# Spread VectorE work of the retention and GLA blocks, earlier GLA heads, state products in pairs, and attention read-outs on ScalarE

## The diff under test

It does five things.

- In the first two blocks the retention norm no longer runs beside the MoBA heads on VectorE, but in six steps at units 49, 50, 52, 53, 54 and 55; the multiplication by the gain and the addition of the bias become two steps. The transposes of its output stand at unit 58 instead of 57.
- The waits behind the two decay stages of GLA are 3 and 5 units instead of 4 and 6, so the four heads begin two units sooner.
- The six products of queries with states of one GLA head are issued behind both intra products, in three pairs; the two of a pair write different halves of the output partitions.
- The chunks that hold attention queries, keys and values (named "head" now) are read out of PSUM by ScalarE, not VectorE.
- The squares and rotations of the queries are spread over GLA heads 1 to 3 and units 45 and 47; ScalarE's key squares stand at unit 41. Query tiles 2 and 3 are transposed behind score 1 of GQA instead of at unit 46.

The counts of signals follow; they are cut here.

```diff
@@ -166,7 +166,7 @@
         return [Chunk(ln, name, weight, tag, k_tiles, c, COLS, c) for c in (0, COLS)]
 
     ra = Chunk(ln, "ra", "w_in_2", "x", KD, RA_F, 2 * GLA_R + BESIDE_RA, at2(AQ))
-    heads = [Chunk(ln, "p", "w_in_2", "x", KD, c, min(COLS, G_A - c), at2(c)) for c in range(AQ + BESIDE_RA, G_A, COLS)]
+    heads = [Chunk(ln, "head", "w_in_2", "x", KD, c, min(COLS, G_A - c), at2(c)) for c in range(AQ + BESIDE_RA, G_A, COLS)]
     gates = [Chunk(ln, "gate", "w_in_2", "x", KD, c, COLS, at2(c)) for c in range(G_A, IN2_COLS, COLS)]
     glu = []
     for c in range(0, FFN, COLS):
...
...
@@ -509,13 +509,14 @@
 
 KV_BANKS = (((0, 0), (0, 2)), ((0, 1), (1, 3)), ((1, 2),), ((1, 1),))
 
-PLAIN_TURNS, DECAY_UNITS = 12, (4, 6)
-LAST_INTER = ((0, 2), (1, 2))
+PLAIN_TURNS, DECAY_UNITS = 12, (3, 5)
+INTER_PAIRS = (((0, 1), (1, 0)), ((2, 0), (1, 1)), ((2, 1), (3, 0)))
 
 MLA_START, BEHIND_TURNS = 20, 1
 MLA_UNITS = [1, 2, 2, 1, 2, 1, 1, 2, 1, 0]
 RET_UNITS = [0, 1, 1, 1, 0]
 MOBA_UNITS = [1, 1, 1, 1, 1, 1, 1, 1, 1, 1]
+RET_OUT, RET_TURN = (49, 50, 52, 53, 54, 55), 58
@@ -734,7 +735,7 @@
         half = lambda a, h: a[MOBA_D * (h % 2):MOBA_D * (h % 2 + 1), h // 2, :]
         softmax_heads("moba", MOBA_H, lambda h: half(L.qT, h), lambda h: half(L.kT, h),
                       lambda t, h: L.proj[:, t, MV + h * MOBA_D:MV + (h + 1) * MOBA_D], MOBA_UNITS)
-        s.to(57)
+        s.to(RET_TURN)
         pe.wait_ge(*n.next("rows_ready"))
         turn_half("ret", 0, lambda t, k: L.y[:, t, COLS + k * P:COLS + (k + 1) * P])
         merged = lambda t, k: L.proj[:, t, G_MLA + k * P:G_MLA + (k + 1) * P]
@@ -834,14 +835,14 @@
             emptied(("gla", "s", h))
             pe.wait_ge(*n.next("states_ready"))
             def out(b):
+                o = [L.mix[:, b, t * GLA_V:(t + 1) * GLA_V] for t in range(NT)]
                 for t in range(NT):
-                    o = L.mix[:, b, t * GLA_V:(t + 1) * GLA_V]
-                    yield nc.tensor.matmul(o, L.seenT[:, h % 2, 0, t, :], gv(slice(0, P), t), start=True, stop=False)
-                    inter = [(c, d, i) for c in (2 * t, 2 * t + 1) for d, i in ((0, c - 1), (1, 2 - c)) if i >= 0]
-                    for m, (c, d, i) in enumerate(inter):
+                    yield nc.tensor.matmul(o[t], L.seenT[:, h % 2, 0, t, :], gv(slice(0, P), t), start=(t == 0), stop=False, skip_group_check=True)
+                for two in INTER_PAIRS:
+                    for c, d in two:
                         r = GLA_CHUNK * (c % 2)
-                        yield nc.tensor.matmul(o[r:r + GLA_CHUNK], L.qT[:, 4 * d + h, c * GLA_CHUNK:(c + 1) * GLA_CHUNK],
-                                               L.states[:, d, i, :], start=False, stop=(m in LAST_INTER[t]))
+                        yield nc.tensor.matmul(o[c // 2][r:r + GLA_CHUNK], L.qT[:, 4 * d + h, c * GLA_CHUNK:(c + 1) * GLA_CHUNK],
+                                               L.states[:, d, 2 - c if d else c - 1, :], start=False, stop=(two == INTER_PAIRS[-1]), skip_group_check=True)
             fill(("gla", "o", h), out)
             s.on(1)
@@ -849,14 +850,19 @@
             gla_head(h)
         s.to(46)
         pe.wait_ge(*n.next("rows_ready"))
-        for j in range(4):
-            turn(("gqa", "q", j), lambda t, k: L.proj[:, t, at2(AQ) + k * P:at2(AQ) + (k + 1) * P], (2 * j, 2 * j + 1))
+        def turn_queries(g, among=(0, 1, 2, 3)):
+            for j in (2 * g, 2 * g + 1):
+                turn(("gqa", "q", j), lambda t, k: L.proj[:, t, at2(AQ) + k * P:at2(AQ) + (k + 1) * P], (2 * j, 2 * j + 1), among=among)
+        turn_queries(0)
         turn(("gqa", "k", 0), lambda t, k: L.proj[:, t, at2(AK) + k * P:at2(AK) + (k + 1) * P], (0, 1))
         s.to(48)
-        for j in range(4):
+        for j in range(2):
             emptied(("gqa", "q", j))
         emptied(("gqa", "k", 0))
         for h in range(AQ_H + 2):
+            if h == 4:
+                for j in (2, 3):
+                    emptied(("gqa", "q", j))
             if h < AQ_H:
                 kv = h // (AQ_H // AKV_H)
                 fill(("gqa", "s", h), lambda b: [nc.tensor.matmul(L.mix[:, b, t * TOK:(t + 1) * TOK], L.qT[:, h, t * P:(t + 1) * P],
@@ -879,6 +885,9 @@
                 pe.wait_ge(*n.next("rows_ready", NT))
                 turn_half("attn", 0, y_tile, (0, 1, 2))
             s.on(1 if 1 <= h <= AQ_H else 0)
+            if h == 1:
+                pe.wait_ge(*n.next("rows_ready"))
+                turn_queries(1, (0, 1, 2))
             if h in (2, 5):
                 pe.wait_ge(*n.next("rows_ready"))
                 turn_half("gla", h // 3, y_tile, (0, 1, 2))
@@ -1177,10 +1186,10 @@
         return L.acc[:, 2 * c.pair:2 * c.pair + 2, :]
 
     def after(c):
-        if c.name == "gate" or c.name == "silu" and ln < LAYERS:
+        if c.name == "gate" or c.name == "silu" and ln < LAYERS or c.name == "head":
             act.wait_ge(*n.at("unit_used", c.final + 1))
             for t in range(NT):
-                last = nc.scalar.activation(L.proj[:, t, c.to:c.to + COLS], pair(c)[:, t],
+                last = nc.scalar.activation(L.proj[:, t, c.to:c.to + c.n], pair(c)[:, t, 0:c.n],
                                             ACT.Sigmoid if c.name == "gate" and ln < LAYERS and G_MOBA <= c.to < G_RET else ACT.Identity,
                                             scale=L.small[:, PRE + t:PRE + t + 1])
             last.then_inc(*n.up(f"pair{c.pair}_drained"))
@@ -1348,22 +1357,22 @@
                 for t in range(NT) for h in range(AQ_H, AQ_H + AKV_H)]
         for h in range(GLA_H):
             s.on(2)
-            if h == GLA_H - 1:
-                c = next(c for c in L.plan.chunks if c.ln == ln and c.col + c.n == G_A)
-                act.wait_ge(*n.at(f"pair{c.pair}_drained", c.turn + 1))
-                for var, _, r in keys:
-                    square(r, var, A_D)
             b = filled(("gla", "o", h))
             for t in range(NT):
                 square(L.mix[:, b, t * GLA_V:(t + 1) * GLA_V], VAR_G + 2 * h + t, GLA_V)
             empty(("gla", "o", h), L.y[:, :, h * GLA_V:(h + 1) * GLA_V], 2 * GLA_V)
             s.on(1)
+        s.to(41)
+        c = next(c for c in L.plan.chunks if c.ln == ln and c.col + c.n == G_A)
+        act.wait_ge(*n.at(f"pair{c.pair}_drained", c.turn + 1))
+        for var, _, r in keys:
+            square(r, var, A_D)
         s.to(43)
         act.wait_ge(*n.next("key_roots"))
         for _, inv, r in keys:
             nc.scalar.activation(r, r, ACT.Identity, scale=L.small[:, inv:inv + 1]).then_inc(*n.up("keys_scaled"))
         s.to(46)
-        for j in range(4):
+        for j in range(2):
             empty(("gqa", "q", j), L.qT[:, 2 * j:2 * j + 2, :], 2 * TOK)
         s.to(48)
         for h in range(AQ_H + 2):
@@ -1386,6 +1395,9 @@
                 s.on(1)
             else:
                 s.on(1 if 1 <= h <= AQ_H else 0)
+                if h == 1:
+                    for j in (2, 3):
+                        empty(("gqa", "q", j), L.qT[:, 2 * j:2 * j + 2, :], 2 * TOK)
                 if h in (2, 5):
                     split_half("gla", h // 3, gla_gain(ln))
                 s.on(1 if 1 <= h < AQ_H else 0)
@@ -1710,7 +1722,7 @@
         return last
 
     def read_out(c):
-        if c.name in ("gate", "plain", "ple", "q_up", "kv_up", "silu", "glu_gate") or c.name == "normed" and (c.weight == "w_out_2" or c.to):
+        if c.name in ("gate", "head", "plain", "ple", "q_up", "kv_up", "silu", "glu_gate") or c.name == "normed" and (c.weight == "w_out_2" or c.to):
             return
         dve.wait_ge(*n.at("unit_used", c.final + 1))
         if c.name == "ra":
@@ -1786,10 +1798,11 @@
                 last = v.tensor_scalar(r, r, col(MOMENTS + 2 * i), col(ROOT + i), ALU.subtract, ALU.mult)
             link(last)
         elif step == 3:
-            for i, op in enumerate((ALU.mult, ALU.add)):
-                link(v.tensor_tensor(o, o, spread(L.params[:, i * COLS:(i + 1) * COLS], 1, NT), op))
+            link(v.tensor_tensor(o, o, spread(L.params[:, 0:COLS], 1, NT), ALU.mult))
+        elif step == 4:
+            link(v.tensor_tensor(o, o, spread(L.params[:, COLS:2 * COLS], 1, NT), ALU.add))
             tell("params_free")
-        elif step == 4:
+        elif step == 5:
             dve.wait_ge(*n.next("silu_ready"))
             link(v.tensor_tensor(o, o, proj[:, :, RG:RG + COLS], ALU.mult))
             if ln == LAYERS - 1:
@@ -1878,14 +1891,15 @@
                 drain(v.tensor_copy(y[:, :, COLS + g * 256:COLS + (g + 1) * 256], mix[:, b, :].rearrange("p (t c) -> p t c", t=NT)), key)
         empty(("moba", "k", 1), L.kT[:, 2:4, :], 2 * TOK)
         s.on(BEHIND_TURNS)
-        dve.wait_ge(*n.dma("params_loaded", 2 * (ln + 1)))
-        softmax_heads("moba", MOBA_H, MOBA_D ** -0.5, MOBA_UNITS, lambda h: retention_out(h - 1) if 1 <= h < 5 else None)
+        softmax_heads("moba", MOBA_H, MOBA_D ** -0.5, MOBA_UNITS, lambda h: None)
         if ln == LAYERS - 1:
```

(67 more changed lines are left out.)

## The computation

```python
# first two blocks: retention, behind its output o (4 heads of 128 values)
mu = jnp.mean(o, axis=-1, keepdims=True)
var = jnp.mean(jnp.square(o - mu), axis=-1, keepdims=True)
o = (o - mu) * lax.rsqrt(var + GN_EPS)
o = o.transpose(0, 2, 1, 3).reshape(B, S, RET_V_W) * gn_w.astype(f32) + gn_b.astype(f32)
return jax.nn.silu(g) * o.astype(g.dtype)

# last two blocks: GLA in chunks of 64 tokens (4 heads, 128 keys, 256 values), forward and backward
o_intra = jnp.einsum('nbhij,nbhjv->nbhiv', scores, v)
def step(state, xs):
    qd, ks, vc, lst = xs
    o = jnp.einsum('bhid,bhdv->bhiv', qd, state)
    state = state * jnp.exp(lst[:, :, 0, :])[..., None] + jnp.einsum('bhjd,bhjv->bhdv', ks, vc)
    return state, o

# last two blocks: attention (8 query heads, 2 key/value heads of 128)
q = apply_axial_rope(rms_norm_2(aq.reshape(b, s, ATTN_HEADS, HEAD_DIM), g_q_norm), cos, sin)
k = apply_axial_rope(rms_norm_2(ak.reshape(b, s, ATTN_KV_HEADS, HEAD_DIM), g_k_norm), cos, sin)
v = av.reshape(b, s, ATTN_KV_HEADS, HEAD_DIM)
branch_b = gqa_attention(q, k, v) @ w_o_attn
```

## Where the time went without the edit

| | |
|---|---|
| time, median of 3 | 1869.43 us (1868.44 to 1869.5) |
| profiled execution, its own time | 1869.57 us |
| span of the profile | 1867.7 us |
| PE busy | 1834.3 us (98%) |
| DVE busy | 1200.7 us (64%) |
| ACT busy | 975.9 us (52%) |
| POOL busy | 127.9 us (7%) |
| granted TensorE clock, mean | 0.997 |

### Profiler output for the unedited kernel

The page is one execution under the profiler, slowest core; times in us unless marked ns, Lnnn a source line. Parts: engine busy times, 40 slices in busy tenths (PEclk is TensorE's granted clock), DMA queues, the critical chain, the costliest instruction groups (busy, mean ns, idle before and its releaser), DMA issues.

```text
span 1867.7 us, 24903 instructions
## 1 busy us (share of the span) xinstructions
PE 1834.3 (98%) x9042; PEld 1511.1 (81%) x9042; DVE 1200.7 (64%) x2090; ACT 975.9 (52%) x1559; POOL 127.9 (7%) x52
## 2 busy tenths in 40 slices
PE   8999999999999999999998999999999999999998
PEld 7887888888887888888876888888877778888886
DVE  6767763546767674556768567555676685675556
ACT  5556554444555654444644656444557356464444
POOL 0000018300000008400000000000000000000000
PEclk9999999999999999999999999999999999999999
DMA  7554565556544655555734445656646354455563
GB/s 244 151 147 146 170 191 181 184 189 197 171 136 136 191 181 176 183 176 173 228 112 123 142 154 172 205 152 209 193 147 198 97 147 135 159 181 181 176 212 108
DMA packets 167773, 315.34 MB, mean 169 GB/s; under 512 B 10250, under 2 KB 22748, under 8 KB 167524
## 3 DMA queue, kind: packets, MB, share of 16 engines
q1 hardware_dynamic: 167332, 313.14, 53.7%
q10 hardware_dynamic: 320, 0.60, 0.1%
HBM read 312.65 MB, written 1.05 MB: 168 GB/s over the span
## 4 chain that ended last, share of the span: by engine, by line
PE 91%; DVE 7%; issue 1%; DMA 1%; ACT 1%; ACTq 0%; DVEq 0%
PE acc L578 80%; PE mix L545 4%; DVE lo L1510 1%; PE mix L874 1%; PE mix L862 1%; DMA raw<-in_w_in 1%; PE mix L605 1%; PE mix L625 1%; PE mix L637 1%; PE mix L843 0%; DVE states L1917 0%; PE mix L805 0%; PE mix L888 0%; PE mix L810 0%; PE mix L830 0%
## 5 line engine op out<-in xcount | busy, mean ns | idle before, releaser
L1071 ACT ACTIVATE hi<-raw 128x1024 fp32r<-128x1024 f32 (+2 forms) x600 | 616.2, 1032 | 532.4 <-PE acc L578 501.4
L1510 DVE TENSOR_TENSOR lo<-raw,hi 128x1024 fp32r<-128x1024 f32 (+3 forms) x552 | 646.7, 1187 | 262.1 <-ACT hi L1071 247.2
L578 PE MATMUL acc<-hi,xTh 128*128 128x512 f32 (+3 forms) x1760 | 690.1, 392 | 9.2 <-DVE lo L1510 7.3
L578 PE MATMUL acc<-hi,xTl 128*128 128x512 f32 (+3 forms) x1760 | 673.6, 383 | 0.0
L578 PE MATMUL acc<-lo,xTh 128*128 128x512 f32 (+3 forms) x1760 | 672.5, 382 | 0.0
L578 PEld LDWEIGHTS acc<-hi,xTh 128*128 128x128 f32 x1760 | 332.3, 189 | 83.7 <-issue 21.0
L578 PEld LDWEIGHTS acc<-hi,xTl 128*128 128x128 f32 x1760 | 331.8, 188 | 64.6
L578 PEld LDWEIGHTS acc<-lo,xTh 128*128 128x128 f32 x1760 | 332.6, 189 | 59.0 <-issue 1.0
L1043 POOL TENSOR_TENSOR lo<-raw,hi 128x1024 fp32r<-128x1024 f32 x48 | 127.7, 2687 | 640.2 <-ACT hi L1071 640.1
L578 PE MATMUL acc<-hi,hTh 128*128 128x512 f32 x432 | 168.9, 391 | 0.0
L578 PE MATMUL acc<-hi,hTl 128*128 128x512 f32 x432 | 168.2, 389 | 0.0
(11 more groups left out here) (224 smaller groups left out, 1532.6 us busy)
## 6 DMA issues: line engine op xcount, KB each, us to landing
raw<-in_w_in SPq DMA_DIRECT2D x192, 512.0 KB, 3.7
raw<-in_w_ffn_in SPq DMA_DIRECT2D x80, 512.0 KB, 4.4
raw<-in_w_mlp_up SPq DMA_DIRECT2D x64, 512.0 KB, 3.9
raw<-in_w_mlp_down SPq DMA_DIRECT2D x64, 512.0 KB, 4.6
raw<-in_w_ffn_out SPq DMA_DIRECT2D x44, 512.0 KB, 4.3
raw<-in_w_out SPq DMA_DIRECT2D x32, 512.0 KB, 4.1
raw<-in_w_o_gla SPq DMA_DIRECT2D x16, 512.0 KB, 3.6
raw<-in_w_o_attn SPq DMA_DIRECT2D x16, 512.0 KB, 3.8
```

The lines of the kernel that those rows point to most:

```text
L578: last = nc.tensor.matmul(out, a[:, t * P:(t + 1) * P], w[:, slot, part, 0:c.n], start=(k == 0 and a is ah and w is L.hi), stop=(k == c.k_ ...
L1071: nc.scalar.activation(L.plan.part(L.hi, u), L.plan.part(L.raw, u), ACT.Copy).then_inc(*n.up("hi_ready"))
L1510: v.tensor_tensor(lo, raw, hi.bitcast(F32), ALU.subtract).then_inc(*n.up("low_by_dve"))
```

## Forecast, written ahead of the run

TensorE, busy 98% of the span, was taken as the bound. Gains of 3.7 + 4.3 + 3 + 2 = 13 us, less 3 for new gaps, left 10 us: 1859.4 us, range 1854.5 to 1864.

## Measured

Run time went down by 0.86%.

The kernel after takes 1853.23 us (median of 4, 1851.97 to 1853.84) against 1869.09 us before in the same comparison: ratio 0.9914, 95% interval 0.9902 to 0.9927, faster by 15.9 us.

What follows compares the result with a forecast made beforehand.

Steps and rivals of the forecast that it cites:

- the state products: Six state products per GLA head, now in opposite-half pairs: 2.7 us with the intra products instead of 3.17, 3.7 us over eight heads.
- the wait for the last GLA head's masks: TensorE's 4.7 us wait at the last GLA head, blamed on VectorE's query rotations just ahead: nearly all goes, 4.3 us.
- the wait for the MoBA probabilities: TensorE's 4.0 us wait for MoBA probabilities, delayed by the retention norm: about 3 us goes with the norm behind MoBA.
- What bounds the kernel: TensorE, busy 98% of the span at full granted clock: only shorter work on it and its short gaps give time back.
- Low parts behind the GLA heads: Behind the last GLA head, VectorE's late low parts leave TensorE 2.34 and 1.08 us idle: about 2 us goes.
- Deduction for new gaps: Moved work opens new gaps, above all roots and rotations in units 41 to 48: 3 us taken off the gain.
- The strongest way to the other side: Pairs overlap no better; VectorE, awaiting ScalarE's read-outs and key squares, has late low parts: about 1875 us; slower given 0.03.

## Review

### Why the gain was larger than forecast

The forecast was 10 us, the gain 15.9. The step that failed is the sum: three of its terms were too small (the state products 3.7 us for a measured 6.2, the wait for the last GLA head's masks 4.3 for 5.1, the wait for the MoBA probabilities 3 for 4.6), and TensorE's clock, worth 1.5 us in the two traces, was put at nothing. The places named were right. One mechanism was missing: the forecast gave nothing to the GLA heads starting two units sooner.

**What bounds the kernel: right.** TensorE is the limit, 98% busy before and 99% after, and nothing but shorter work on it, fewer gaps in it or less time at half clock could move the time. From before to after its busy time fell by 7.4 us and its gaps by 8.3 us.

**The state products: 3.7 us forecast, 6.2 us measured.** These are the six products of queries with states of each GLA head. The forecast took the price of six paired products of another kind, 1.64 us, and 1.1 us for the two intra products; by these prices a head saves 0.43 us and eight heads 3.4 us, where it wrote 3.7. Measured are 1.44 and 0.96 us: 2.40 us a head against 3.17 before, eight times. The borrowed price was 0.20 us too high; why the other kind costs more was not taken apart. Half outputs cost 0.43 us a pair and 0.16 us to enter (one pair 0.59, two 1.02, three 1.44 us). Before, three of them stood behind each intra product and cost as much as two pairs, so there were four slots and now there are three: 0.42 us of the 0.77. The other 0.35 us is the price of a full product between the half outputs, which the run with it put back between the pairs showed (2.75 us a head). The Trainium skill, TensorEngine Tiling (Array Packing), section Tiling Modes, says that a change of the tiling mode drains the engine; the trace agrees in so far as one detour to a full output and back costs 0.35 us, and a drain itself is not to be seen in it. That low and high halves now alternate is not what helps: in their old order behind both intra products they took the same 2.40 us and the kernel 1853.47 us. The Trainium skill, TensorE: Matmul & The Clock Gate, section Why this matters for your kernels, says that small outputs at distinct column groups run at the same time; the trace agrees, as two neighbours of opposite halves cost one slot of 0.43 us, whichever comes first.

**The wait for the last GLA head's masks: 4.3 us forecast, 5.1 us measured.** The masks are VectorE's masked scores, which the last kv products of a head (keys with values) wait for. The profile's list of waits had 4.7 us, counted from the modelled end of the last matmul, and the forecast discounted even that. From start to start the groups with the wait took 5.14 and 5.61 us against 2.62 and 2.63 after: waits of 2.51 and 2.47 us and 0.5 us of half clock; 0.15 us more went in the groups of the second head. The cause that the forecast named, rotations directly ahead of the masks, is only a part: with the rotations put back alone the wait did not return. It is a race of two engines. Before, VectorE needed 13.04 us from the masks of the third head to those of the last and TensorE only 10.52, because the heads fell among units with short chunks. Two units sooner gave TensorE 12.22 us of work there, and the read-outs and rotations taken away left VectorE 9.73 us (12.22 less 2.49 idle). With the new state products and neither of the two moves the wait was 3.28 us; with the heads late again it was 0.35 us, with read-outs and rotations both back 1.22 us: each of the two moves removes most of it, and neither all.

**The MoBA probabilities: 3 of 4.0 us forecast, 4.6 us measured** from start to start, all of it gone (12.09 to 8.56 us in four groups, and 1.06 us in two more places). With the norm put back alone the kernel took 1856.47 us, 3.2 us more. Right in mechanism, too small.

**Low parts behind the GLA heads: 2 us forecast, 2.0 us measured** (3.89 to 1.91 us). The agreement is in part luck: the old gaps of 3.89 us went altogether, and a new one of 0.97 and 0.95 us opened at unit 44 of each block.

**Deduction for new gaps: 3 us forecast, 3.05 us measured** beside that one. They are where the first contexts of GQA wait for ScalarE's copy (2.15 us), and in the units behind MoBA (0.9 us). The first is gone when the rotations are put back, so it comes from the late rotations, as forecast, though it lies behind the units that the forecast named; the second is gone when the norm is put back. The size was a guess that came out.

**The clock: nothing forecast, 1.5 us measured in the traces.** In the execution of the kernel before, TensorE had a granted clock of 0.51, 1.2 GHz instead of 2.4, from 1497.60 to 1501.00 us, behind its wait of 2.33 us for the masks of the last head. It cost 0.5 us in that group and 0.95 us behind it, and the kernel after has no such stretch there. What other executions show fits: the mean granted clock was 0.995 to 0.998 in twenty-one of the kernel before and 0.998 or 0.999 in four of the kernel after. How much of the difference between the medians it makes is not known.

**The main cause of the 15.9 us,** then, in the sizes that the traces show: 6.2 us of shorter intra and state products, 5.1 us of wait for the masks, 4.6 us of wait for the MoBA probabilities, 2.0 us of late low parts and 1.5 us of half clock, less 3.05 us of new gaps and 0.5 us of small differences: 15.8 us. The terms are not independent. The kernel before with the new state products alone gained 3.2 us, not 6.2, though the products were just as short: TensorE then waited 3.28 us for VectorE at the last head of each block instead of 2.51 and 2.47, and 1.2 us longer for low parts behind it. The relief of VectorE and the earlier heads are what let the products count: with read-outs and rotations back the kernel took 1863.32 us, of which about 3 us are two more stretches at half clock, and with the heads late 1860.51 us, while the read-outs back alone cost nothing clear of the noise (1853.41 us; 1.1 us in the trace) and the rotations back alone about 2 us (1854.83 us, span 2.2 us longer).

The strongest way to the other side, pairs that overlap no better and low parts late because VectorE waits for ScalarE's read-outs, did not come: the pairs took 0.43 us each, and with the read-outs back on VectorE the time was no shorter.

With the heads late again the loss of about 7 us divides, in its trace, into 2.1 us a block at the first transposes of queries and keys, 2.0 us a block at the transposes of query tiles 2 and 3, and 0.35 us a block of masks, less 0.97 us a block of a low part no longer late. At the first place TensorE waits for VectorE, at the second for ScalarE, which had waited 5.80 us for VectorE. What stays open is whether TensorE's clock falls because of the waits: behind a wait of 1.81 us at one place it fell in one kernel and not in another.

### What to carry to other kernels

Size a wait of the bounding engine from start to start of its neighbours, not from the list of waits: here 5.0 us for a listed 4.7, and 4.6 for a listed 4.0. Look at the granted clock of the stretch first, since half clock looks like a longer wait or longer work: here it was 0.5 us of a group of 5.61. Where two engines meet twice, compare what each has to do between the meetings; the difference is the wait, and work taken from either side, or the meeting moved to where the bounding engine has more of its own, removes it. So parts that cost about 1 and 2 us alone cost 10 together here, 3 of them by the clock. On TensorE, put products that fill half of the outputs behind one another and keep full ones out from between them; whether low or high came first in a pair did not matter in the two orders that were run.

### What the hardware showed that was not expected

- A full product between half-output ones costs 0.35 us more than ahead of them. The two intra products took 0.52 and 0.62 us where they stood apart and 0.96 us together; the rest is the second entry into half outputs.
- Two half-output products side by side on the same half cost no more than two on opposite halves, as long as each has a partner of the other half on its other side: both orders of six took 1.44 us.
- A half-output product without a partner costs as much as a pair: three of them took 1.01 us, two pairs 1.02 us.
- A kernel part can be shorter on the limiting engine by 6.2 us and the kernel by 3.2 us only, at 98% busy time of that engine: the share of busy time does not say that all work on it counts.
- TensorE fell to half clock for a stretch in a kernel in which it was 98% busy, and a full weight product then took 0.43 us from start to start instead of 0.23.
